# A macaron transformer on eight cores: weight units of eight blocks, low parts written over the raw copies, one growing ring of raw slots

## The diff under test

Every weight unit now has at most 8 blocks; the down projections' blocks of consecutive tiles are laid one behind the other, so that a tile of 11 or 22 blocks takes parts of units. The low part is written over the raw copy in its slot, so `w_lo` buffers are gone, and a slot is loaded again once TensorE has used the unit. `w_hi` has eight buffers, and the splits may run up to eight units ahead (six at the start of the out projection, from within attention). The raw slots are one first-in, first-out ring: 10 from the start, 20 from the third unit of the near stages, 23 and then 24 in the own stage. The splits within the window attention are placed anew, up to all eight units of its output projection. The layouts of the weights in HBM follow.

```diff
-SPLITS_IN = {10: 1, 12: 2, 14: 3, 16: 4}
+SPLITS_IN = {6: 1, 8: 2, 10: 3, 12: 4, 14: 5, 16: 6}
...
-UNIT = FH * P
-W_SLOTS = 4
-RAW_A = 4
-RAW_MORE = 5
-
-RAW_LATE = 10
+UNIT = 8
+HI_SLOTS = 8
+SLOTS = 10
+SLOTS_TAIL, SLOTS_ROPE, SLOTS_XG, SLOTS_ACT = 2, 1, 5, 2
+SLOTS_NEAR, SLOTS_ROPE_P = 3, 1
...
+            if kind == "dn" and st.act is not None:
+                for src in t.sources:
+                    units.append(dict(src=src, blocks=UNIT))
+                    st.made.append(len(units) - 1)
+                t.blocks = [(st.made[(t.index * t.k + k) // UNIT], (t.index * t.k + k) % UNIT) for k in range(t.k)]
+                t.units = sorted({u for u, _ in t.blocks})
+            else:
+                t.units = []
+                for src, n in t.sources:
+                    t.units.append(len(units))
+                    units.append(dict(src=src, blocks=n))
+                    t.blocks += [(t.units[-1], k) for k in range(n)]
             t.last_unit = t.units[-1]
+            for k, (u, blk) in enumerate(t.blocks):
+                if blk == units[u]["blocks"] - 1 or k == len(t.blocks) - 1:
+                    at["done"] += 1
+                    t.ends[k] = at["done"]
+                    if blk == units[u]["blocks"] - 1:
+                        units[u]["done"] = at["done"]
+            t.done = at["done"]
...
     def down(n, halves, near, last, norm):
-        tiles = [Tile("down", "h", d, [(w["dn"][(n * 2 + half) * KD + d, :, :], FH * P) for half in halves],
-                      k=FH * len(halves), near=near) for d in range(KD)]
+        k = FH * len(halves)
+
+        def units_of(d):
+            from_unit = n * 2 * FH + halves[0] * FH
+            to = [-(-(i * k) // UNIT) for i in (d, d + 1)]
+            return [w["dn"][from_unit + i, :, :, :] for i in range(*to)]
+
+        tiles = [Tile("down", "h", d, units_of(d), k=k, near=near) for d in range(KD)]
...
-    occupant = {}
-    ring = RAW_A + RAW_MORE
-    at_ring = (first_late_unit - first_near_unit) % ring
-    late = [ring + i for i in range(RAW_LATE)] + [(at_ring + i) % ring for i in range(ring)]
+    joins = {first_near_unit + 2: [("tail", i) for i in range(SLOTS_TAIL)] + [("rope", i) for i in range(SLOTS_ROPE)] +
+             [("xg", i) for i in range(SLOTS_XG)] + [("act", i) for i in range(SLOTS_ACT)],
+             first_own_unit + 4: [("near", i) for i in range(SLOTS_NEAR)],
+             first_own_unit + 16: [("rope_p", i) for i in range(SLOTS_ROPE_P)]}
+    free, occupant = deque(("own", i) for i in range(SLOTS)), {}
     for u, un in enumerate(units):
-        if u < first_near_unit:
-            un["slot"] = u % RAW_A
-        elif u < first_late_unit:
-            un["slot"] = (u - first_near_unit) % ring
-        else:
-            un["slot"] = late[(u - first_late_unit) % len(late)]
+        free.extendleft(reversed(joins.get(u, [])))
+        un["slot"] = free.popleft()
         un["before"] = occupant.get(un["slot"])
+        un["turn"] = 1 if un["before"] is None else units[un["before"]]["turn"] + 1
         occupant[un["slot"]] = u
+        free.append(un["slot"])
     return stages, units
...
+        def slot_pair(name, offset):
+            pair = [nc.alloc_sbuf_tensor_at(f"{what}_{name}", [P, UNIT, P], dt, offset=offset)[:, :, :]
+                    for what, dt in (("raw", F32), ("w_lo", F32R))]
+            return pair
+
+        for i in range(SLOTS_XG):
+            slot["xg", i] = slot_pair(f"xg{i}", c[0])
+            c[0] += UNIT * P * 4
         assert c[0] <= end_xg
+        c = [at_xg]
+        for i in range(SLOTS_NEAR):
+            slot["near", i] = slot_pair(f"near{i}", c[0])
+            c[0] += UNIT * P * 4
+        assert c[0] <= at_xg + KD * 2 * NEAR * 4
...
-        raw_slots = [place(f"raw{i}", [P, UNIT], F32) for i in range(RAW_A)]
-        raw_more.append(place("raw_more4", [P, UNIT], F32))
-        at_raw = cursor[0] - (RAW_A + 1) * UNIT * 4
-        raw_slots += raw_more
-        at_w = cursor[0]
-        w_hi = [place(f"w_hi{i}", [P, UNIT], F32R) for i in range(W_SLOTS)]
-        w_lo = [place(f"w_lo{i}", [P, UNIT], F32R) for i in range(W_SLOTS)]
-
+        for i in range(SLOTS):
+            slot["own", i] = slot_pair(f"own{i}", cursor[0])
+            cursor[0] += UNIT * P * 4
+        w_hi = [place(f"w_hi{i}", [P, UNIT, P], F32R)[:, :, :] for i in range(HI_SLOTS)]
+
+        at_tab = cursor[0]
         tab = place("tab", [P, 4, T], F32)
-
-
-        c = [at_xg]
-        late_slots = [place(f"raw_late{i}", [P, 1, D], F32, c)[:, :, :] for i in range(3)]
-        assert c[0] <= at_xg + KD * 2 * NEAR * 4
-        late_slots += [h[:, :, NEAR + i * P:NEAR + (i + 1) * P] for i in range(2)]
-        late_slots.append(tab[:, :, NEAR:NEAR + D // 4])
-        c = [at_w]
-        w_tails = place("w_tails", [P, 2 * W_SLOTS, UNIT], F32, c)
-        late_slots += [w_tails[:, :, D + i * P:D + (i + 1) * P] for i in range((UNIT - D) // P)]
-        c = [at_raw]
-        raw_tails = place("raw_tails", [P, RAW_A, UNIT], F32, c)
-        late_slots.append(raw_tails[:, :, D:D + D // RAW_A])
-        assert len(late_slots) == RAW_LATE
+        slot["rope_p", 0] = slot_pair("rope_p", at_tab)
+        slot["rope", 0] = slot_pair("rope", at_tab + 2 * T * 4)
+
+        h_lo = nc.alloc_sbuf_tensor_at("w_lo_tail", [P, KD, T], F32R, offset=at_h)
+        for i in range(SLOTS_TAIL):
+            cols = slice(NEAR + i * P, NEAR + (i + 1) * P)
+            slot["tail", i] = [h[:, :, cols], h_lo[:, :, cols]]
...
-        def landed_count(u):
-            return 16 * (1 + sum(units[v]["slot"] == units[u]["slot"] for v in range(u)))
-
-        landing = [landed_count(u) for u in range(len(units))]
-
-        def shaped(u):
-
-            n, i = units[u]["width"], units[u]["slot"] - RAW_A - RAW_MORE
-            hi, lo, src = w_hi[u % W_SLOTS][:, 0:n], w_lo[u % W_SLOTS][:, 0:n], units[u]["src"]
-            if i < 0:
-                return src, raw_slots[units[u]["slot"]][:, 0:n], hi, lo
-            raw = late_slots[i]
-            src, hi, lo = (x.rearrange("p (a b) -> p a b", a=raw.shape[1]) for x in (src, hi, lo))
-            return src, raw, hi, lo
+        def raw_of(u):
+            return slot[units[u]["slot"]][0][:, 0:units[u]["blocks"], :]
+
+        def lo_of(u):
+            return slot[units[u]["slot"]][1][:, 0:units[u]["blocks"], :]
+
+        def hi_of(u):
+            return w_hi[u % HI_SLOTS][:, 0:units[u]["blocks"], :]
+
+        def unit_done(u):
+            return units[u]["done"]
...
                 un = units[u]
                 if un["before"] is not None:
 
-                    sp.wait_ge(lo_ready, un["before"] + 1)
-                elif un["slot"] >= RAW_A + RAW_MORE:
-                    late_free(un["slot"] - RAW_A - RAW_MORE)
-                elif u >= RAW_A:
+                    sp.wait_ge(used, unit_done(un["before"]))
+                else:
+                    slot_free(un["slot"][0])
+                sp.dma_start(raw_of(u), un["src"]).then_inc(landed[un["slot"]], 16)
+
+            def slot_free(where):
+
+                if where == "tail":
+
+                    sp.wait_ge(xg_lo_ready, KD * 2)
+                elif where == "rope":
+
+                    sp.wait_ge(placed, proj.placed)
+                elif where in ("xg", "act"):
 
                     sp.wait_ge(o_lo, DH)
                     sp.wait_ge(m_lo, MH)
-                src, raw, _, _ = shaped(u)
-                sp.dma_start(raw, src).then_inc(landed[un["slot"]], 16)
-
-            def late_free(i):
-
-                k_tile, v_tile, _ = swa.tiles
-                if i < 3:
-
-                    sp.wait_ge(used, v_tile.last_unit + 1)
-                elif i < 5:
-
-                    sp.wait_ge(xg_lo_ready, KD * 2)
-                elif i < 6:
-
-                    sp.wait_ge(placed, proj.placed)
-                elif i < 9:
-
-                    sp.wait_ge(used, k_tile.units[0])
-                else:
-
-                    sp.wait_ge(lo_ready, k_tile.units[0])
+                elif where == "near":
+
+                    sp.wait_ge(used, swa.tiles[1].done)
+                elif where == "rope_p":
+
+                    sp.wait_ge(q_placed, 2)
...
-            for u in range(RAW_A, len(units)):
+            for u in range(4, len(units)):
...
-                        u = t.units[k // FH] if st.act is not None else t.units[0]
-                        if k % FH == 0 or k == 0:
+                        u, blk = t.blocks[k]
+                        if blk == 0 or k == 0:
                             pe.wait_ge(lo_ready, u + 1)
                         if st.act is None:
                             x = o_act
@@ -652,8 +674,8 @@
                                 pe.wait_ge(act_lo_ready, st.act - t.k + k + 1)
                             x = act_near if st.near else act_all
                         mm = (near_tokens if st.near else all_tokens)(
-                            banks(t), u, k % FH, x[:, k, :, :], k == 0, k == t.k - 1)
```

(125 more changed lines are left out.)

43 lines of the change are left out of this document (20 added, 23 removed).

## The program it belongs to

```python
def swiglu(x, w_gate, w_up, w_down):
    return (jax.nn.silu(x @ w_gate) * (x @ w_up)) @ w_down
...
    for l in range(DEPTH):
        h = h + 0.5 * swiglu(rms_norm(h, ffn1_norm[l]), ffn1_w_gate[l], ffn1_w_up[l], ffn1_w_down[l])
        hn = rms_norm(h, mix_norm[l])
        if l % 2 == 0:
            ... h = h + ab_mixer(hn, ...)     # differential and latent attention
        else:
            ... h = h + swa_mixer(hn, ...)    # window attention with sinks
        h = h + 0.5 * swiglu(rms_norm(h, ffn2_norm[l]), ffn2_w_gate[l], ffn2_w_up[l], ffn2_w_down[l])
    h = rms_norm(h, final_norm)
    return h[:, BLOCK:]
```

## Baseline

| | |
|---|---|
| time, median of 3 runs | 1089.39 us (1089.33 to 1090.36) |
| span of the profiled execution, slowest core | 1088.5 us |
| spans of the 8 cores | 1084.5 to 1088.5 us |
| PE / PEld busy | 1036.1 us (95%) / 988.9 us (91%) |
| DVE / ACT / POOL busy | 701.0 (64%) / 503.0 (46%) / 218.6 us (20%) |
| DMA | 168.36 MB, mean 155 GB/s |
| chain that ended last | PE 81%, DVE 9%, issue 5%, DMA 2% |

### Profiler output for the unedited kernel

One profiled execution on the slowest core, in us unless ns is written; L12 is line 12 of the kernel. 1 busy time (PEld: TensorE's weight loads), 2 busy tenths in 40 slices (PEclk: granted clock), 3 DMA queues, 4 the chain that ended last, 5 costly groups with the idle time before them and its releaser, 6 DMA issues.

```text
span 1088.5 us, 18451 instructions; the slowest of 8 cores (1084.5 to 1088.5 us)
## 1 busy us (share of the span) xinstructions
PE 1036.1 (95%) x7470; PEld 988.9 (91%) x7470; DVE 701.0 (64%) x977; ACT 503.0 (46%) x843; POOL 218.6 (20%) x203
## 2 busy tenths in 40 slices
PE   5999999999999999998899999999999999868996
PEld 5999999999999999998577899999999999748973
DVE  5544542244444545657655899977698877767995
ACT  5422331232232223213544666665566665647993
POOL 0000000000001330000011354442344442101980
PEclk9999999999999999999999999999999999988999
DMA  9533433233243213213001977885577875599994
GB/s 251 153 97 91 121 100 78 62 95 97 86 126 100 78 59 97 79 30 97 20 22 57 279 242 216 253 270 173 167 232 222 261 262 164 163 300 267 281 294 146
DMA packets 66291, 168.36 MB, mean 155 GB/s; under 512 B 5152, under 2 KB 31776, under 8 KB 66080
## 3 DMA queue, kind: packets, MB, share of 16 engines
q1 hardware_dynamic: 66208, 167.20, 51.2%
HBM read 166.92 MB, written 0.26 MB: 154 GB/s over the span
## 4 chain that ended last, share of the span: by engine, by line
PE 81%; DVE 9%; issue 5%; DMA 2%; ACT 1%; POOL 1%; SPq 0%; POOLq 0%; DVEq 0%; ACTq 0%
PE tile L558 41%; PE tile L566 21%; PE tile L568 10%; DVE w_lo L1278 5%; PE aux L771 1%; PE tile L930 1%; DMA h<-x_t 1%; DMA raw<-w_gu 1%; PE aux L576 1%; PE tile L739 1%; PE aux L586 1%; PE aux L759 1%; ACT w_hi L996 1%; DVE neg_max L1525 0%; PE aux L690 0%
## 5 line engine op out<-in xcount | busy, mean ns | idle before, releaser
L996 ACT ACTIVATE w_hi<-raw 128x1024 fp32r<-128x1024 f32 (+2 forms) x173 | 183.3, 1062 | 357.1 <-PE tile L558 324.2
L558 PE MATMUL tile<-xg,w_hi 128*128 128x264 f32 x1760 | 289.6, 287 | 11.6 <-DVE xg L1288 10.8
L558 PEld LDWEIGHTS tile<-xg,w_hi 128*128 128x128 f32 x1760 | 245.8, 191 | 12.2 <-issue 11.5
L1278 DVE TENSOR_TENSOR w_lo<-raw,w_hi 128x1024 fp32r<-128x1024 f32 (+2 forms) x173 | 220.2, 1274 | 50.7 <-ACT w_hi L996 47.6
L566 PE MATMUL tile<-xg_near,w_hi 128*128 128x416 f32 x720 | 217.1, 367 | 2.6 <-DVE xg_near L1288 2.6
L568 PE MATMUL tile<-xg_near,w_lo 128*128 128x208 f32 x720 | 186.3, 259 | 0.0
L558 PE MATMUL tile<-xg,w_lo 128*128 128x264 f32 x880 | 178.4, 285 | 0.0
L1278 DVE TENSOR_TENSOR w_lo<-raw_more,w_hi 128x1024 fp32r<-128x1024 f32 (+1 forms) x90 | 125.5, 1400 | 21.6 <-ACT w_hi L996 19.3
L566 PEld LDWEIGHTS tile<-xg_near,w_hi 128*128 128x128 f32 x720 | 135.0, 188 | 3.7 <-DVE xg_near L1288 3.1
L568 PEld LDWEIGHTS tile<-xg_near,w_lo 128*128 128x128 f32 x720 | 137.6, 191 | 0.0
L558 PEld LDWEIGHTS tile<-xg,w_lo 128*128 128x128 f32 x880 | 136.7, 190 | 0.0
(11 more groups left out here) (261 smaller groups left out, 1457.6 us busy)
## 6 DMA issues: line engine op xcount, KB each, us to landing
raw<-w_gu SPq DMA_DIRECT2D x92, 512.0 KB, 4.3
raw_more<-w_gu SPq DMA_DIRECT2D x62, 512.0 KB, 4.8
raw<-w_dn SPq DMA_DIRECT2D x31, 704.0 KB, 5.1
raw_more<-w_dn SPq DMA_DIRECT2D x17, 704.0 KB, 5.9
raw<-w_ab SPq DMA_DIRECT2D x17, 512.0 KB, 3.8
raw<-w_abo SPq DMA_DIRECT2D x8, 512.0 KB, 4.2
w_tails<-w_gu SPq DMA_DIRECT2D x7, 512.0 KB, 7.9
raw_late<-w_gu SPq DMA_DIRECT2D x6, 512.0 KB, 11.3
```

What stands on the lines that cost most here:

```text
L558: mm = pe.matmul(pair[:, bank, 0:HALF_T], wt, x[:, part, bank * HALF_T:(bank + 1) * HALF_T], start=start and n == 0, stop=stop and n == 2)
L996: act.activation(hi, raw, ACT.Copy).then_inc(hi_ready, 1)
L1278: dve.tensor_tensor(lo, raw, hi, ALU.subtract).then_inc(lo_ready, 1)
```

## Timing with the edit

The edit hardly moved the run time (-0.38%).

| | before | after |
|---|---|---|
| time, median | 1089.88 us (1089.33 to 1091.07, 4 runs) | 1085.97 us (1085.62 to 1086.20, 4 runs) |
| ratio to before, 95% interval | | 0.9962 (0.9950 to 0.9973) |
| span of the profiled execution | 1088.5 us | 1083.6 us |

What follows compares the result with a forecast made beforehand. TensorE itself was taken as the limit for most of the span, with gains only where it waits for weights. Four terms of 2.5 us plus some 1 us at stage edges took 1089.4 to 1078.4 us, range 1070 to 1086.

Steps and rivals of the forecast that it cites:

- four places where TensorE waited for weights: The only places where the change could give time: 2.5 us each, 10 in sum, plus some 1 us at stage edges.
- Attention itself is not touched: Claim that attention, like the first 25 us, neither gains nor loses; TensorE is busy 424.42 of 425.00 us from 25 to 450.
- the way to the other side: Slots held until used and splits delaying in-order engines in the down projections cost more than is won: some 1093 us; slower 0.06.
- The near stages' start: At 610 to 620 us, ten slots instead of four let loads run ahead during attention, returning about 2.5 us.
- The query row: Window attention's query weights: six units split before the stage begins take three splits off the chain, about 2.5 us.
- The window attention's output projection: Paced by eight splits, 9.17 us against 7.4 us of matmuls; splitting within the attention gives about 2 us, up to 1 more.
- The own gate and up projections: No gain: two splits of 1275 ns per tile hold VectorE to 2.55 us a tile, as before.
- The last down projection: TensorE is busy 3.39 of 5.00 us there; a filled DMA queue and eight units split ahead give 2.5 us.
- The filled gap in the DMA queue ahead of the window attention: DMA share of 0.32 from 920 to 940 us, filled by the larger ring; part of the final down projection's 2.5 us.

## Looking back

### Why the forecast missed the size: the splits were charged nothing where they were moved to

The forecast was 1078.4 us, 11 us under the kernel before, from four places where TensorE waited for weights. Measured were 1085.97 us: faster, but by 3.9 us, a third of that. The main cause is that splits (VectorE's subtractions that make a weight unit's low part) were moved to where VectorE's time is on the chain, and the forecast put their cost there at nothing. With the splits around attention placed as in the kernel before and all else as changed, the kernel took 1079.48 us (0.9909 of before, 0.9893 to 0.9926): some 6 us of the gain were given back in the middle of the kernel (6.5 us by the times, 5.4 us by the start of TensorE's last matmuls). On the other side the lead of eight units pays for the net gain: with a lead of four from the own tokens' gate and up projections on, the kernel took 1089.87 us, as before.

- **"Attention itself is not touched" failed, and cost 1.5 us.** The change places six splits in attention instead of four, beginning in beats 6 and 8, where the row maxima follow on VectorE in program order. Two splits of 1.22 us there put TensorE back by 1.5 us in all. The diff says it outright (`SPLITS_IN`), and the profile before showed the row maxima on the chain; the forecast counted what the splits save later and not what they cost where they stand.
- **A lead of eight was charged nothing at the out projection, and cost 4.3 us, the larger part.** The rule "eight units ahead" made VectorE do two splits, 2.36 us, ahead of the first residual addition, which frees the accumulator that TensorE needs. The wait grew from 0.57 to 2.78 us, on all eight cores, and the clock was at 0.5 for 3.4 or 6.8 us, from within the wait or shortly behind it: 4.3 us together. With one split a tile there the wait was 0.6 us, the clock stayed at its upper level, and the kernel took 1083.02 us. The forecast did name in-order engines held up by splits as the way to the other side, but as a matter of down projections in which units are shared, and priced it at the whole gain or nothing.
- **The near stages' start, forecast 2.5 us: over-sized.** The term took all of TensorE's idle time from 610 to 620 us on the slowest core, core 4, as the loads'. But both waits there, 1.41 and 1.17 us, ended with VectorE's `xg_near`, the normalised input, and four of the eight cores waited only 0.9 us in all. With the splits around attention as before, a wait of 0.9 us for `xg_near` stays on every core though no load is late there; from the out projection's third tile to the first near tiles TensorE then gains nothing on four cores and 0.6 to 2.3 us on the others (0.7 us by the medians). In the changed kernel, where TensorE comes later, the waits are gone and the gain is 1.8 us.
- **The query row, forecast 2.5 us: right.** It takes 9.41 us where it took 11.78, with six of its units split ahead.
- **The window attention's output projection, forecast 2 us and up to 1 us more: wrong in place.** The row of eight units went from 8.34 to 7.69 us only, because the splits on VectorE that stood on the chain mostly overlapped with TensorE. But the own tokens' first four tiles of gate and up behind it went from 14.62 to 12.85 us; the lower clock there, from 984.6 us for 10.2 us before, became 3.4 us. Against that the clock of core 4 now falls at 956.0 us, within the scores, and at 966.2 us, where before it fell at 950.4 and 960.7 us, on either side of the scores; their matmuls take 5.91 us instead of 3.08. From the query row's end to the fifth own tile TensorE gains 1.3 us in all.
- **The own gate and up projections, forecast no gain: nearly so.** Tiles 5 to 22 take 45.77 us after 46.64. TensorE is busy 19.89 of 20.00 us from 1020 to 1040 us although VectorE, busy 20.00 us, sets the pace with the 2.6 us of its work for a tile. The Trainium skill's page Trainium Kernel Development and Optimization, section Performance Expectations, says that matmul busy time is a bad metric for how close a kernel is to roofline because matmuls are pipelined; this stage agrees.
- **The last down projection, forecast 2.5 us: under-sized, it gave 5.6 us (28.55 to 22.92 us).** The forecast read only the idle time of one window of 5 us, of a stage of nearly 30 us. The stage was paced by splits: with a lead of four units again it took 26.75 us and the kernel 1089.87 us. With eight units split ahead TensorE takes each of the first 14 units in about 0.93 us, and the other eight in VectorE's 1.14 us. The filled gap in the DMA queue ahead of the window attention, which the forecast gave as the other reason, is not enough: it was filled with the lead of four too. A ring of 13 instead of 20 slots in the near stages left the gap filled as well and changed neither that stage nor the time (1085.90 us). The other 1.8 us of the stage fit the waits for loads that went, and stay argued, since no run took the late ring away alone.

In sum, the forecast's range held the time only by luck, as two errors partly offset each other: 6.4 us of loss left out, of which 5.8 us are the splits', and 3 us of gain under-counted at the end.

### What to carry to other kernels

Work that runs ahead on an in-order engine is paid for where it is placed: for each piece that moves, ask what stands behind it in that engine's program and whether TensorE waits for that, above all the instruction that frees an accumulator. Deepen a lead inside a stage where the engine has slack, one piece per tile, and not at a stage's edge. Where a stage uses units faster than they are split, the lead at its entry counts: here TensorE could use a unit in 0.93 us where VectorE split one in 1.14 us, and four further units split before the stage made it 3.8 us shorter.

### What the runs showed of the hardware

- A single wait of 2.78 us in a stretch that was otherwise busy came with a clock of 0.5 on all eight cores of the three runs that had the wait (the changed kernel, and it with the ring of 13 or with the lead of four in the own stages), for 3.4 us on some and for 6.8 us on others. With a wait of 0.6 us at the same place the clock fell on none of the eight cores of the three others. In the kernel before, a wait of 1.95 us at the near stages' start was followed by 3.4 us at 0.5 on one core, and the first waits of 0.92 to 1.71 us there on the other seven by none. From the end of the wait the next 40 matmuls take 6.1 us at the upper level (6.5 us in the kernel before), 7.7 us with 3.4 us of the lower and 8.4 to 9.0 us with 6.8 us: so the clock costs 1.6 to 2.9 us, about as much as the 2.2 us that the wait grew by. The Trainium skill, page TensorE: Matmul & The Clock Gate, section What's actually happening, has the array at one of two rates, 1.2 or 2.4 GHz, released by activity. The trace agrees: pairs of matmuls come every 0.56 or every 0.30 us.
- The clock also falls with no wait: in the kernel after, core 4 runs 24 matmuls of one column each back to back from 421.3 to 424.3 us, and its clock is at 0.5 from 423.5 us for 6.8 us; on four other cores it falls there for 3.4 us, on three it does not.
- Writing the low part over the raw copy costs VectorE nothing that shows: the same subtraction of 128x1024 had means of 1274 and 1350 ns in its two largest groups after, and of 1282 and 1348 ns in those before.
